# A hybrid decoder layer on 8 cores: weight tiles, attention scores and the input's transfers in another order

## The edit

The numbers of tiles, of bytes and of matmuls stay. The ZNQ tiles are placed between the V and NK tiles, the first half of MERGE between NK, Q and TOKV, CK before and CV behind five more MERGE tiles; the `strips` matmuls move with them on TensorE. The bias and attention scores and the compressed keys move ahead of, or between, the last state steps on TensorE, VectorE and ScalarE. Buffers and PSUM banks are reassigned for that. The four quarters of x all go on SyncE's queue, ahead of tile 0, and the stream no longer waits for x before tile 1; `tokb` and the constants are issued by ScalarE after its fourth piece of x, not before its first. The rest of the diff is new names of tiles and other bank numbers.

```diff
-T_K = 0
-T_V = T_K + N_K
...
-T_SK = (T_WQ[0] + N_WQH, T_WQ[1] + N_WQH)
-N_TILES = T_SK[1] + 1
+PLAN = (_names("K", 0, 4) + _names("V", 0, 2) + _names("ZNQ", 0, 2) + _names("V", 2, 3) + _names("ZNQ", 2, 4)
+        + _names("V", 3, 4) + _names("ZNQ", 4, 6) + _names("NK", 0, 1) + _names("ZNQ", 6, 8) + _names("NK", 1, 3)
+        + _names("MERGE", 0, 4) + _names("NK", 3, 4) + _names("MERGE", 4, 6) + _names("Q", 0, 4) + _names("TOKV", 0, 1)
+        + _names("MERGE", 6, 7) + _names("TOKV", 1, 2) + _names("MERGE", 7, 8) + _names("CK", 0, 2) + _names("MERGE", 8, 13)
+        + _names("CV", 0, 2) + _names("MERGE", 13, 16) + _names("A", 0, 4) + _names("B", 0, 4) + _names("OUT", 0, 8)
+        + _names("WQ0", 0, 8) + _names("SK", 0, 1) + _names("WQ1", 0, 8) + _names("SK", 1, 2))
+N_TILES = len(PLAN)
+TILE = {name: n for n, name in enumerate(PLAN)}
...
         @block.sync
         def _(sp):
-            for quarter in (0, 2):
+            for quarter in range(4):
                 part = slice(2 * quarter, 2 * quarter + 2)
                 sp.dma_start(xT[:, part, :], x[:, part, :]).then_inc(sem(f"x{quarter}_in"), 16)
             for n in range(N_TILES):
-                if n == 1:
-
-                    for quarter in (1, 3):
-                        sp.wait_ge(sem(f"x{quarter}_in"), 16)
...
             pe.wait_ge(sem("silu_done"), N_K)
+            gates_and_queries(0)
+            gates_and_queries(1)
             for p in range(2):
...
+            gates_and_queries(2)
+            gates_and_queries(3)
+            pe.wait_ge(sem("v_raw"), 2)
+            project(bank(7, 0, T), "V", 3)
...
+            gates_and_queries(4)
+            gates_and_queries(5)
             pe.wait_ge(sem("sse_ready"), 1)
...
             features(0)
-            pe.wait_ge(sem("v_raw"), N_V)
+            gates_and_queries(6)
+            gates_and_queries(7)
+            pe.wait_ge(sem("a_evac"), 1)
...
+            pe.wait_ge(sem("z_evac"), 2)
+            pe.transpose(bank(5, T, P), nqrow, ident).then_inc(sem("ownT_done"), 1)
             features(2)
...
+            pe.wait_ge(sem("nq_ready"), 1)
+            for n in range(4):
+                merge(n)
+            pe.wait_ge(sem("a_evac"), 3)
+            pe.wait_ge(sem("BTrev_in"), 64)
+            mm(bank(3), flip, BTrev.rearrange("p g j -> p (g j)")).then_inc(sem("BT_done"), 1)
             features(3)
...
-            gates_and_queries(3)
+            pe.wait_ge(sem("kc_evac"), 2)
+            for g in range(G):
+                for b in range(2):
+                    m = mm(bank(6 + g, b * T, T), nq[rows_of(g), :, :], nsaf[rows_of(g), 1 + b, :], start=(b == 0))
+                m.then_inc(sem("s_done"), 1)
             pe.wait_ge(sem("vb_ready"), 2)
...
-            gates_and_queries(4)
+            merge(9)
+            merge(10)
...
         @block.scalar
...
-            for quarter in (1, 3):
-                part = slice(2 * quarter, 2 * quarter + 2)
-                act.dma_start(xT[:, part, :], x[:, part, :]).then_inc(sem(f"x{quarter}_in"), 16)
-            act.dma_start(tokw, tokb).then_inc(sem("tokb_in"), 16)
-            act.dma_start(cst, consts).then_inc(sem("consts_in"), 16)
...
                 copy(hT[:, k, :], xT[:, k, :], par[:, R_NM + k:R_NM + k + 1]).then_inc(sem("gained"), 1)
+                if k == 3:
+                    act.dma_start(tokw, tokb).then_inc(sem("tokb_in"), 16)
+                    act.dma_start(cst, consts).then_inc(sem("consts_in"), 16)
```

More of the change, by code:

```diff
@@ L33, with _names @@
 N_TOKV, N_ZNQ, N_CMP, N_MERGE, N_B, N_A, N_OUT, N_WQH = 2, 8, 2, 16, 4, 4, 8, 8
-MERGE_CUT = 4
-T_K = 0
-T_V = T_K + N_K
[L37 to L47, removed]
-T_SK = (T_WQ[0] + N_WQH, T_WQ[1] + N_WQH)
-N_TILES = T_SK[1] + 1
+def _names(kind, first, last):
+    return [(kind, n) for n in range(first, last)]
+PLAN = (_names("K", 0, 4) + _names("V", 0, 2) + _names("ZNQ", 0, 2) + _names("V", 2, 3) + _names("ZNQ", 2, 4)
[6 more added lines that the diff above has]
+TILE = {name: n for n, name in enumerate(PLAN)}
 ROWS_ORDER = (0, 2, 4, 6, 1, 3, 5, 7)
@@ L212, in build @@
         bstr = kd0[:, T:2 * T]
-        q64, nqrow = U2[:, 0:T], U2[:, T:T + P]
+        q64, nqrow = U2[:, 0:T], choice[:, 2 * T:2 * T + P]
         rbc = choice[:, 0:T]
@@ L326, in arrived, with project @@
                 return slot(n)
-            def project(o, tile, first=False):
-                w = arrived(tile).rearrange("p (k c) -> p k c", k=KT)
+            def project(o, kind, n, first=False):
+                w = arrived(TILE[kind, n]).rearrange("p (k c) -> p k c", k=KT)
                 for k in range(KT):
@@ L335, in project, with strips @@
                 m.then_inc(sem("tiles_used"), 1)
-            def strips(b, c0, tile, rows, first, last):
-                w = arrived(tile)
+            def strips(b, c0, kind, n, rows, first, last):
+                w = arrived(TILE[kind, n])
                 for s in range(STRIPS):
@@ L350, in _ @@
                 mm(bank(7, 0, T), ones, S.rearrange("p q e -> p (q e)")[:, 0:T])
-            project(bank(2, 0, T), T_K, first=True)
+            project(bank(2, 0, T), "K", 0, first=True)
             pe.wait_ge(sem("tokb_in"), 16)
@@ L380, in _ @@
             for n in range(2, N_K):
-                project(bank(2 + n, 0, T), T_K + n)
-            project(bank(6, 0, T), T_V)
+                project(bank(2 + n, 0, T), "K", n)
+            project(bank(6, 0, T), "V", 0)
             pe.wait_ge(sem("bsel_ready"), 1)
@@ L394, in _, with gates_and_queries @@
             mm(ps[0:H, 0, 0:N_BIAS], rel, E).then_inc(sem("bias_done"), 1)
-            project(bank(7, 0, T), T_V + 1)
+            project(bank(7, 0, T), "V", 1)
+            def gates_and_queries(k):
+                strips(5, 0, "ZNQ", k, own(k), k == 0, k == KT - 1)
             pe.wait_ge(sem("sqk_ready"), N_K)
@@ L415, in _ @@
                             keys = kT[rows_of(p), q, spots(i, b, SUB)]
-                            m = mm(ps[strip(b), 4 + p, c0:c0 + SUB], keys, keys, start=(i + q == 0))
+                            m = mm(ps[strip(b), 2 + p, c0:c0 + SUB], keys, keys, start=(i + q == 0))
             m.then_inc(sem("gram_done"), 1)
-            project(bank(2, 0, T), T_V + 2)
-            pe.wait_ge(sem("v_raw"), 2)
+            pe.wait_ge(sem("v_raw"), 1)
+            project(bank(6, 0, T), "V", 2)
             for p in range(2):
+                if p:
+                    pe.wait_ge(sem("gram_done"), 2)
                 for i in range(TT_):
                     for q in range(HP):
-                        c0 = (256 if p == 0 else 0) + SUB * (HP * i + q)
+                        c0 = (0 if p == 0 else 256) + SUB * (HP * i + q)
                         for b in range(3):
[L425 to L428, removed]
+                            m = mm(ps[strip(b), 4, c0:c0 + SUB], kT[rows_of(p), q, spots(i, b, SUB)],
+                                   kT[rows_of(p), q, spots(i, b + 1, SUB)], start=(p + i + q == 0))
+                m.then_inc(sem("gram_done"), 1)
+            gates_and_queries(2)
+            gates_and_queries(3)
+            pe.wait_ge(sem("v_raw"), 2)
+            project(bank(7, 0, T), "V", 3)
             def turned_rows(b, source, i, done):
@@ L464, in queries, with merge @@
             def queries(t):
-                w = arrived(T_Q + t).rearrange("p (k c) -> p k c", k=2)
+                w = arrived(TILE["Q", t]).rearrange("p (k c) -> p k c", k=2)
                 for k in range(2):
                     for s in range(2):
-                        m = mm(ps[rows_of(s), 5, 0:T], hT[:, 2 * t + k, T - 64:T], w[:, k, T * s:T * s + T],
+                        m = mm(ps[rows_of(s), 4, 0:T], hT[:, 2 * t + k, T - 64:T], w[:, k, T * s:T * s + T],
                                start=(t + k == 0), stop=(2 * t + k == KT - 1))
                 m.then_inc(sem("tiles_used"), 1)
-            def gates_and_queries(k):
-                strips(5, 0, T_ZNQ + k, own(k), k == 0, k == KT - 1)
+            def merge(n):
+                strips(5, SW * (n // KT), "MERGE", n, own(n % KT), n % KT == 0, n % KT == KT - 1)
             pe.wait_ge(sem("t16_ready"), 1)
@@ L517, in _ @@
             m.then_inc(sem("tt_done"), 1)
-            pe.wait_ge(sem("nk_raw"), 4)
+            merge(4)
+            merge(5)
             for t in range(N_Q):
@@ L545, in _ @@
             token_values(1)
+            merge(7)
             pe.wait_ge(sem("silu_done"), N_K + N_V)
@@ L548, in _, with compressed @@
                 turned_rows(2 + i, vT, i, "vrows_done")
+            def compressed(s, half, b):
+                if half == 0:
+                    pe.wait_ge(sem("kcbd_ready"), 4 * s + 4)
+                w = arrived(TILE[("CK", "CV")[s], half]).rearrange("p (l e) -> p l e", l=16)
+                for l in range(16):
+                    ll = half * 16 + l
+                    m = mm(ps[strip(l % STRIPS), b, 0:DH], kcbd[:, s, ll, :, :], w[:, l, :],
+                           start=(ll < STRIPS), stop=(ll >= 32 - STRIPS))
```

(156 more changed lines are left out.)

111 lines of the change are left out of this document (33 added, 78 removed).

## What the kernel has to compute

```python
h = rms_norm(x, norm_mix)
proj = h @ w_in      # GDN q/k/v/z/beta/decay, NSA q / K,V / gates, merge gates
qkv = jax.nn.silu(causal_depthwise_conv(qkv, conv_w))
oa = gated_delta_rule_chunked(qa, ka, va, g, beta)
oa = rms_norm(oa, gdn_norm) * jax.nn.silu(z)
ya = oa @ w_branch_a
yb = nsa_attention(qb, kvb, gb, ...) @ w_branch_b   # compressed, selected, window branch
x = x + (sigmoid(gate_a) * ya + sigmoid(gate_b) * yb) @ w_out
x = x + peer_ffn(rms_norm(x, norm_ffn), w_query, sub_keys, expert_u, expert_v)
out = rms_norm(x, norm_final)
```

## The kernel as it stood

| | us |
|---|---|
| median of 3 runs (lowest, highest) | 290.52 (290.0, 291.11) |
| the profiled execution, its own time | 289.24 |
| its span on the slowest core (all cores: 283.1 to 287.4) | 287.4 |
| TensorE busy in the span | 192.4 (67%) |
| VectorE, ScalarE, GpSimd busy | 141.3, 59.6, 71.6 |
| bytes moved | 78.72 MB, mean 274 GB/s |
| tile of the stream, issue to landing (median) | 13.7 |
| chain that ended last, by engine | PE 41%, DMA 40%, DVE 8%, issue 7% |

### Its profile

How to read it: one execution, slowest core, us unless ns; L and a number is a source line. 1 busy time by engine, 2 the same in 40 slices (tenths; PEclk the granted TensorE clock), 3 DMA queues, 4 the chain that set the end, 5 groups by cost and what they waited for, 6 DMA issues and landing times.

```text
span 287.4 us, 5612 instructions; the slowest of 8 cores (283.1 to 287.4 us)
## 1 busy us (share of the span) xinstructions
PE 192.4 (67%) x2327; PEld 116.8 (41%) x2327; DVE 141.3 (49%) x434; ACT 59.6 (21%) x153; POOL 71.6 (25%) x88
## 2 busy tenths in 40 slices
PE   7298999899699999989857767541065333343333
PEld 5276888788587877656411221200010000000000
DVE  0428896978534121351301049259887445444542
ACT  2320455011230011634301230302211000000003
POOL 1154013423123410000000005172067544532000
PEclk9688997999799999999985557555555555555555
DMA  6599999942036658899999999999999999999970
GB/s 112 200 226 315 316 350 323 358 141 95 5 99 196 223 163 272 235 325 323 332 352 344 319 317 343 337 340 335 343 344 345 315 341 341 322 342 347 330 273 18
DMA packets 17897, 78.72 MB, mean 274 GB/s; under 512 B 2173, under 2 KB 2581, under 8 KB 13904
## 3 DMA queue, kind: packets, MB, share of 16 engines
q1 hardware_dynamic: 11904, 42.54, 45.1%
q0 software_dynamic: 5152, 34.57, 35.8%
q10 hardware_dynamic: 816, 1.25, 1.9%
HBM read 78.22 MB, written 0.14 MB: 273 GB/s over the span
## 4 chain that ended last, share of the span: by engine, by line
PE 41%; DMA 40%; DVE 8%; issue 7%; ACT 2%; POOL 2%; ACTq 0%; POOLq 0%
PE ps L322 39%; DMA ring<-in_experts,choice 20%; DMA ring<-in_stream 12%; DMA shared<-in_experts,choice 5%; DMA shared<-in_x 3%; DVE vb L1281 2%; DVE kd L1004 1%; POOL shared L1495 1%; PE ps L432 1%; ACT shared L772 1%; POOL ring L1495 1%; DVE La L1344 0%; ACT choice L962 0%; DVE choice L1299 0%; DVE choice L1295 0%
## 5 line engine op out<-in xcount | busy, mean ns | idle before, releaser
L322 PE MATMUL ps<-shared,ring 128*128 128x256 f32 x192 | 50.4, 424 | 5.4 <-ACT shared L772 5.4
L322 PEld LDWEIGHTS ps<-shared,ring 128*128 128x128 f32 x192 | 40.2, 214 | 12.8 <-DMA ring<-in_stream 5.8
L322 PE MATMUL ps<-ring,La 128*32 128x256 f32 x128 | 17.3, 634 | 37.3 <-DVE La L1344 37.3
L1495 POOL DMA_INDIRECT shared<-in_experts,choice x16 | 19.2, 1202 | 68.0 <-DVE choice L1288 56.6
L322 PE MATMUL ps<-shared,La 128*32 128x256 f32 x128 | 17.3, 634 | 24.0 <-DVE La L1344 21.9
L1495 POOL DMA_INDIRECT ring<-in_experts,choice x15 | 20.1, 1341 | 33.1 <-PE ps L322 31.5
L322 PE MATMUL ps<-ring,shared 128*32 128x256 f32 (+3 forms) x384 | 26.9, 330 | 1.0 <-issue 1.0
L1360 DVE CUSTOM_DVE_ANT_0 TTf<-shared,TTf 128x1024 f32<-128x1024 f32 x16 | 19.6, 1227 | 15.6 <-DMA shared<-in_experts,choice 15.6
L1360 DVE CUSTOM_DVE_ANT_0 TTf<-ring,TTf 128x1024 f32<-128x1024 f32 x16 | 19.6, 1224 | 15.1 <-DMA ring<-in_experts,choice 15.0
L322 PEld LDWEIGHTS ps<-ring,La 128*32 128x32 f32 x128 | 3.2, 141 | 51.4 <-DVE La L1344 51.4
L962 ACT ACTIVATE choice<-choice 128x1 f32<-128x1 f32 x32 | 6.5, 203 | 77.5 <-DVE choice L1360 71.5
(11 more groups left out here) (337 smaller groups left out, 288.4 us busy)
## 6 DMA issues: line engine op xcount, KB each, us to landing
ring<-in_stream SPq DMA_DIRECT2D x80, 512.0 KB, 13.7
shared<-in_x SPq DMA_DIRECT2D x2, 256.0 KB, 7.1
shared<-in_x ACTq DMA_DIRECT2D x2, 256.0 KB, 10.2
rowc<-in_rowp POOLq DMA_DIRECT2D x1, 448.0 KB, 10.2
cst<-in_consts ACTq DMA_DIRECT2D x1, 444.0 KB, 11.2
ring<-in_experts,choice POOLq DMA_INDIRECT x17, 20.0
BTrev<-bias_scratch POOLq DMA_DIRECT2D x4, 64.0 KB, 4.0
shared<-in_experts,choice POOLq DMA_INDIRECT x16, 18.1
```

The source lines that it names most:

```text
L322: return pe.matmul(o, lhsT, rhs, start=start, stop=stop, skip_group_check=True)
L1495: pool.indirect_dma_start(gslot[n % GSLOTS], None, experts, bass.IndirectOffsetOnAxis(ap=eidx[:, n:n + 1], axis=0))\
```

## On the chip

Change in run time: -4.1%.

The changed kernel takes 278.91 us (median of 4 runs, 277.51 to 279.19) against 290.81 us (4 runs beside it): a ratio of 0.9587, 95% interval 0.9553 to 0.9621, or 11.9 us less. An execution in which the cores of one die show a lower granted clock and take some per cent longer is left out of the medians; there was one, 290.18 us, of the kernel with the tile order alone. The changed kernel's profiled execution has a span of 277.4 us on the slowest core (all cores: 268.6 to 277.4), against 287.4.

The account below looks back on a forecast made before the run. TensorE was taken to bound 60 to 120 us and transfers 120 to 278 us. Terms 7.5 + 1.5 + 0.5 minus 0.5 gave 9 us, so 281.5 us, with 8 chances in 10 between 276 and 287.

Parts of the forecast that it names:

- What bounds the kernel: 60 to 120 us: TensorE the limit, DMA engines busy 0.49; 120 to 278 us: DMA saturated, TensorE waiting for tiles.
- the ring 18 tiles ahead at A, B and OUT: Weight stream: cheap own-token tiles free slots early, so transfers should lead by 18 tiles when TensorE reaches these tiles.
- The tail: OUT and WQ0 tiles, from 142.9 us on: all 16 present, they end near 158.6 rather than 166.1 us, 7.5 us.
- The start: Before the first projection: x has a free queue, may give 1 to 2 us, counted as 1.5.
- New waits in the state steps: TensorE's middle stage: newly exposed waits cost about 0.5 us; its own sum up to 142 us stays.
- The gathers: From the first gather on: some 4 leftover stream tiles no longer compete for the DMA engines, 0.5 us gained.
- The strongest way to be slower: Scores between state steps, with fewer filler strips, stretch TensorE's middle stage beyond the tail's gain: about 293 us; slower 0.08.
- The sum: Whole kernel: 7.5 + 1.5 + 0.5 for the competing tiles, minus 0.5, is 9 us gained.

## Review

### Why the prediction held, and which terms were mis-sized

The main cause of the 11.9 us is the order of the tiles in the weight stream. Before, TensorE used all-token tiles slowly up to 120 us, the ring of 18 slots stayed full (an all-token tile cost TensorE about 3.6 us, an own-token tile about 0.5) and the DMA engines were busy 49% of the time from 60 to 120 us; behind that they were saturated, and the OUT and WQ0 tiles came one by one, about 1.56 us each ((165.00 - 144.70) / 13). With own-token tiles between the all-token ones the slots come free earlier, and when TensorE works through OUT and WQ0 it waits for none of their tiles: from the first OUT tile to the first sub-key scores it takes 10.9 us instead of 23.8 (between the medians of the 8 cores). With the same kernel made to hold back the tiles from the third OUT tile on until the B tiles had been used, that stage took 28.4 us and the whole 295.96 us, against 278.91. With the tile order alone, start and scores as before, the kernel took 283.05 us against 291.14, with the stage at 10.8 us.

- *What bounds the kernel* (TensorE in the middle, transfers behind it): right. Waits for stream tiles behind 140 us were 10.6 us before and 1.5 us after, on the slowest cores. The prediction also wanted the ring 18 tiles ahead at A, B and OUT: when the first A tile began, the transfers of 18 tiles beyond those used had been issued on every core. Not all of them had landed: at the first OUT tile 10 had, on the four cores whose landings the trace gives in full, where it was 1 or 2 on three such cores before.
- *The tail, 7.5 us for OUT and WQ0 tiles that are there when TensorE wants them*: this is the term that failed in size; the stage became 12.9 us shorter. The prediction added eight OUT tiles at 0.64 us and eight WQ0 tiles at 1.08 us. But both rows stood between waits: the 0.64 us at a granted clock of 1.00 (142.0 to 149.2 us), the 1.08 us at 0.50 (149.2 to 167.0 us). Once the tiles were there TensorE waited for none of them, the granted clock was 1.00 from 150 to 160 us, and 64 OUT matmuls took 3.66 us, 0.46 us a tile, the WQ0 tiles 1.93 us for four. Of the two levels (1.2 and 2.4 GHz) the stage moved from mostly the lower to mostly the upper (0.50 from 149.2 to 167.0 us before, 0.89 from 142 to 164 us after). The trace of the kernel before already had the same shape without gaps, in its B tiles and in the first two OUT tiles:

```profile
139.47 1.93 PE L322 MATMUL ps<-ring,obT 128*32 128x256 f32 x32 [0.37 <-ACT obT L772]
142.93 1.07 PE L322 MATMUL ps<-ring,mixT 128*32 128x256 f32 x16
```

That is 0.48 to 0.54 us for eight matmuls. As an estimate from these rows, 16 tiles at 0.48 us and the 2 us between them end near 152.6 rather than 166.1 us, 13.5 us earlier. The Trainium skill (TensorE: Matmul & The Clock Gate, What's actually happening) says that the engine's default is the throttled clock and that activity releases it. The two traces agree: from 149.2 to 167.0 us before, with a wait ahead of nearly every tile, the clock stood at 0.50, and from 150 to 160 us after, with no tile waited for, at 1.00.

- *The start, 1.5 us*: it gave nothing that could be measured in the changed kernel. x was in ScalarE's hands a little earlier (its last pieces done by 11.5 us, before 13.5), but tile 0 now came behind x on the same queue: the first projection began at 11.70 us instead of 12.49 and took 6.19 us instead of 5.50, so it ended at 17.9 to 18.0 us in both; the granted clock in it was 0.59 where it had been 0.67. With the old start put back into the changed kernel it took 278.69 us against 278.91. Of the two kernels with the attention scores back behind the state steps, the one with the old start took 283.05 us and the one with the new start 282.18; with single runs from 282.07 to 283.98 us, 0.9 us of gain there is neither shown nor excluded. The Trainium skill (DMA: Bandwidth & Descriptors, Issuing engines are not separate DMA queues) says that transfers of all issuing engines run on the same 16 DMA engines and interleave. The traces agree: on one queue x alone had landed 3.0 us earlier (9.6 us instead of 12.6), but x and tile 0 together only 1.0 us earlier (11.66 instead of 12.62).
- *New waits in the state steps, 0.5 us, with TensorE's own sum up to 142 us unchanged*: mis-sized as well. The first OUT tile came 2.6 us later (143.95 us instead of 141.31), and with the tile order alone 7.7 us later (149.03 us). TensorE's idle time between 30 us and the A tiles rose from 5.2 to 6.6 us (median of the cores), and its granted clock from 40 to 90 us fell from 0.93 to 0.89 (mean of the cores); as an estimate, 50 us at 0.93 are 52.2 us at 0.89, so 2.2 us, and with 1.4 us of idle time this would more than cover the 2.6 us. This part was read from the traces, not isolated.
- *The gathers, 0.5 us from tiles that no longer compete*: near in size, but not shown. From the first gather to the end it took 112.9 us instead of 113.3. The kernel whose OUT and WQ0 tiles were held back took 112.4 us there, and those with late scores or the old start 113.2 to 113.6, so 0.4 us is within what the kernels differ by anyway.
- *The strongest way to be slower, scores between the state steps stretching the middle stage*: the opposite was so. With the scores back behind the state steps the kernel took 282.18 us. Few own-token tiles are left there to fill the time of ScalarE's exponentials, and TensorE waited 1.43 us for them at one place; the early scores are worth 3.3 us. The danger that the prediction saw in the middle stage was real, but it came from the moved tiles (7.7 us with the order alone) and not from the early scores.

The sum was 9 us and the measurement 11.9: a tail 5.4 us larger, against 1.5 us for the start that did not come and 2.1 us more lost in the middle. That gives 10.8 us, where the profiled executions differ by 11.1. So the mechanism was right, but that the time came within 2.6 us of the forecast owes something to luck: the errors had opposite signs.

### What to carry to other kernels

Where one engine bounds the first half and the transfers the second, look at the order in which the ring's slots come free: cheap users of large tiles belong between the costly ones, since each frees a slot for little time. The lead that this builds is worth at most what the later stage loses by waiting, and work that filled waits before has to be replaced where it is taken away. For a stage that stops waiting, do not take durations from rows between waits; take them from the same shape where the engine ran without a gap.

### What the runs showed of the hardware

The clock is part of the price of a wait. The same eight-matmul tile took 0.46 us back to back at a granted clock of 1.00. Waited for, it took 0.64 us while the clock was still 1.00 (kernel before, 142.0 to 149.2 us) and 1.08 us once it was 0.50 (149.2 to 167.0 us); with its wait it cost 1.56 us. And a single wait of 1.43 us, at 131.7 to 133.1 us in the kernel with late scores (core 4), was followed by matmuls at the lower level up to 139.0 us: four transposes at 1.09 us instead of 0.66, a merge tile at 1.08 us instead of 0.64 (the same rows of core 4 in the changed kernel).
